# Norm factors made on all partitions by one fp32 matmul and GpSimd's power, in an encoder block on eight cores

**Trace summary.** One profiled execution on the slowest core, in us unless ns is written; L12 is line 12 of the kernel. 1 busy time (PEld: TensorE's weight loads), 2 busy tenths in 40 slices (PEclk: granted clock), 3 DMA queues, 4 the chain that ended last, 5 costly groups with the idle time before them and its releaser, 6 DMA issues.

```text
span 2930.4 us, 65237 instructions; the slowest of 8 cores (2897.3 to 2930.4 us)
## 1 busy us (share of the span) xinstructions
PE 2746.1 (94%) x23456; PEld 1328.2 (45%) x23456; DVE 1131.8 (39%) x1675; ACT 2247.7 (77%) x2556; POOL 393.3 (13%) x368
## 2 busy tenths in 40 slices
PE   3888989999999999999999999999999999999887
PEld 2674444444444444444444444444444544444333
DVE  5984456443333422222243222243222333323543
ACT  2566988899999998888788888878999988783111
POOL 2450222044333400000000000000000000000000
PEclk8777999999999999999999999999999999999899
DMA  6673442456665433333554433464212244533554
GB/s 166 206 256 101 95 113 58 109 126 135 141 150 140 107 108 110 106 107 90 146 139 103 115 111 111 118 167 131 70 57 57 79 132 122 168 112 105 147 147 130
DMA packets 163237, 358.31 MB, mean 122 GB/s; under 512 B 21680, under 2 KB 58864, under 8 KB 153648
## 3 DMA queue, kind: packets, MB, share of 16 engines
q1 hardware_dynamic: 153904, 308.66, 35.6%
q0 software_dynamic: 9024, 45.48, 8.7%
HBM read 342.90 MB, written 68.30 MB: 140 GB/s over the span
## 4 chain that ended last, share of the span: by engine, by line
PE 81%; DVE 6%; DMA 5%; issue 4%; ACT 3%; SPq 0%; POOL 0%; DVEq 0%; ACTq 0%; POOLq 0%
PE ps L1123 36%; PE ps L1036 10%; PE ps L1104 9%; PE ps L1021 8%; PE ps L1020 7%; PE ps L1035 5%; PE ps L1051 4%; ACT P L1190 1%; DMA xf<-x_T 1%; DVE xb L299 1%; DMA m_scr<-mr 1%; PE ps L197 1%; DMA rrep<-r_scr 1%; PE ps L190 1%; DMA lt<-m_scr 1%
## 5 line engine op out<-in xcount | busy, mean ns | idle before, releaser
L1190 ACT ACTIVATE P<-ps 128x1024 bf16<-128x1024 f32 x1676 | 1657.3, 1029 | 255.7 <-PE ps L1020 165.2
L1036 PE MATMUL ps<-P,VA 64*128 64x512 bf16 x3356 | 822.8, 378 | 4.2 <-DVE o L1245 4.1
L1035 PE MATMUL ps<-P,vb 64*128 64x512 bf16 x3348 | 822.1, 378 | 0.8 <-DVE o L1245 0.8
L1123 PE MATMUL ps<-yT,W 64*128 64x512 bf16 x2128 | 546.4, 377 | 2.1 <-DVE acc L1371 1.2
L1021 PE MATMUL ps<-qc,KA 64*128 64x512 bf16 x2048 | 415.6, 379 | 23.7 <-ACT P L1190 13.4
L1020 PE MATMUL ps<-qc,kb 64*128 64x512 bf16 x2048 | 405.3, 378 | 12.5 <-ACT P L1190 6.9
L1190 ACT ACTIVATE oaT<-ps 128x1024 bf16<-128x1024 f32 x372 | 375.1, 1029 | 50.4 <-PE ps L1020 32.6
L1036 PEld LDWEIGHTS ps<-P,VA 64*128 64x128 bf16 x3356 | 278.0, 94 | 96.8 <-issue 18.1
L1123 PEld LDWEIGHTS ps<-yT,W 64*128 64x128 bf16 x2128 | 191.1, 94 | 232.2 <-issue 52.8
L1035 PEld LDWEIGHTS ps<-P,vb 64*128 64x128 bf16 x3348 | 270.6, 94 | 56.3 <-issue 20.2
L1123 PE MATMUL ps<-aT,W 64*128 64x512 bf16 x1120 | 289.1, 378 | 2.1 <-DMA W<-w_scr 2.1
(11 more groups left out here) (210 smaller groups left out, 3072.3 us busy)
## 6 DMA issues: line engine op xcount, KB each, us to landing
W<-w_scr SPq DMA_DIRECT2D x352, 256.0 KB, 3.2
kb<-k_scr SPq DMA_DIRECT2D x128, 256.0 KB, 3.0
vb<-v_scr SPq DMA_DIRECT2D x128, 256.0 KB, 3.8
kxf<-x_T SPq DMA_DIRECT2D x14, 2048.0 KB, 17.7
w_scr<-w_all POOLq DMA_DIRECT2D x100, 256.0 KB, 6.6
xf<-x_T SPq DMA_DIRECT2D x16, 1024.0 KB, 9.6
oaT<-x_T SPq DMA_DIRECT2D x16, 1024.0 KB, 10.9
ktb<-tab_b SPq DMA_DIRECT2D x16, 512.0 KB, 7.5
```

The lines of the kernel that those rows point to most:

```text
L1035: return p.e.matmul(out, lhsT=f.vb[i % 4][r, (kt % 8) * 128:(kt % 8 + 1) * 128], rhs=rhs, start=start, stop=stop)
L1036: return p.e.matmul(out, lhsT=g.VA[r, kt, 64 * m:64 * m + 128], rhs=rhs, start=start, stop=stop)
L1123: ins = p.e.matmul(bank_ap(g, it.bank), lhsT=lhsT, rhs=rhs, start=start, stop=last)
L1190: a.e.activation(out=f.P[n % RP][:], in_=g.PS[n % 2][:], func=AF.Exp, scale=0.125).then_inc(f.a_p, 1)
```

**Starting point.**

| what | value |
|---|---|
| median of 3 runs | 2951.94 us (2934.03 to 3175.07) |
| the profiled execution's own time | 2931.47 us |
| span of its slowest core (core 7) | 2930.4 us |
| busy, PE / ACT / DVE / POOL | 2746.1 / 2247.7 / 1131.8 / 393.3 us |
| 1100 to 1300 us: PE / ACT busy, clock | 199.21 / 171.98 of 200 us, 1.00 |
| 1700 to 1900 us: PE / ACT busy, clock | 199.11 / 167.57 of 200 us, 1.00 |
| 2700 to 2800 us: PE / DVE busy, clock | 73.96 / 52.26 of 100 us, 0.86 |
| 2860 to 2931 us: PE / DVE busy, clock | 55.52 / 22.88 of 71 us, 0.92 |
| PE waits for VectorE's products kt, 230 to 640 us | 6.4 and 5.3 us |

**Computes.**

```python
def rms_norm(x, g):
    xf = x.astype(jnp.float32)
    y = xf * lax.rsqrt(jnp.mean(xf * xf, axis=-1, keepdims=True) + NORM_EPS)
    return (y * g.astype(jnp.float32)).astype(x.dtype)
# D_MODEL 1024, BATCH 2, SEQ 8192, DEPTH 1, D_FF 2816
h = rms_norm(x, norm_mix)
aq, ak, av, bq, bk, bv, ga, gb = split_cols(h @ w_in)
# branch A: 8 query heads over 2 key/value heads of 64, q and k normed, axial rotary
oa = gqa_attention(aq, ak, av)
# branch B: 4 heads of two softmaxes, rotary
ob = diff_attention(bq, bk, bv, lam)          # (p0 - lam * p1) @ v, 128 wide
ob = rms_norm(ob, subln_b) * (1.0 - lambda_init)
y = sigmoid(ga) * (oa @ w_proj_a) + sigmoid(gb) * (ob @ w_proj_b)
x = x + y @ w_out
h = rms_norm(x, norm_ffn)
x = x + (silu(h @ w_gate_ffn) * (h @ w_up_ffn)) @ w_down_ffn
return rms_norm(x, norm_final)
```

**Change tried.** Before, the sum over partitions puts the 512 token sums into 4 columns; GpSimd raises 128x4 values to the power -0.5, stores them to DRAM, waits, and reads them back on all partitions. Now one fp32 matmul with a matrix of ones gives each sum on all partitions, ScalarE scales all 512 columns, and GpSimd's power over 512 columns writes the factors where VectorE reads them. The denominators of branch B (L2, RL) still go through DRAM. The FFN norm of the fourth query block is made on ScalarE by logarithm and exponential, as the final norm of that block already is. In the plan, values of a key block come before its keys in the first block, a block ends with the later of its two last items, first loads of weights come one slot earlier and two a slot, several distances (MS, YB, GT, NL, H, OUT) are set anew, and `late` moves the use of a factor back when two powers lie close together.

```diff
-        values = [Item("VB", (b - 1, t), 8, 0) for t in range(4)] if b else []
+        values = [Item("VB", (b - 1 if b else 0, t), 8, 0) for t in range(4)] if b != 1 else []
...
-    return 20 if i == 1 else plan.at[("QB", (i - 1, 3))].last + 3
+    return 22 if i == 1 else plan.at[("QB", (i - 1, 3))].last + 5
+
+
+def block_end(plan, b):
+
+    ends = [plan.at.get(("VB", (b, 3))), plan.at.get(("KY", (b, 1)))]
+    return None if any(x is None or x.last is None for x in ends) else max(x.last for x in ends)
...
-        return 4 if key[0] < 2 else after("VB", (key[0] - 2, 3), 16)
+        end = block_end(plan, key[0] - 2) if key[0] >= 2 else None
+        return 4 if key[0] < 2 else None if end is None else end + 16
     if k == "QA":
-        return xn_slot(plan, key[0]) + 12 if key[1] == 0 else after("QB", (key[0], key[1] - 1), 1)
+        return xn_slot(plan, key[0]) + 14 if key[1] == 0 else after("QB", (key[0], key[1] - 1), 1)
...
-        return after("MS", CHUNKS.index(("B", 3, key[0])), 12)
+        return after("MS", CHUNKS.index(("B", 3, key[0])), 12 if key[0] < 3 else 9)
     if k == "WO":
         return after("YB", (key[0], 7), 3)
     if k == "GT" and key[1] == 0:
-        return after("NF", (key[0],), 19)
+        return after("NF", (key[0],), 16 if key[0] < 3 else 4)
...
-        for c in [c for c in BCH if ("L2", c) in plan.at and plan.at[("L2", c)].last is not None and plan.at[("L2", c)].last + 22 == s]:
+        for c in [c for c in BCH if ("L2", c) in plan.at and plan.at[("L2", c)].last is not None and plan.at[("L2", c)].last + (12 if c == NCH - 1 else 22) == s]:
...
-                if it is not None and it.last is not None and s == it.last + (4 if s > FULL + 8 else 6):
+                if it is not None and it.last is not None and s == it.last + (10 if (kind, qc) == ("DN", 2) else 4 if s > FULL + 8 else 6):
...
+    if qc == 3:
+        return e + 3 + c
     if e + 12 >= FULL:
         return e + 8 + c
-    return e + 12 + (c if kind == "NF" and qc < 2 else 2 * c)
+    return e + 9 + (c if kind == "NF" and qc < 2 else 2 * c)
...
+    late, free = {}, 0
+    for it in sorted((it for it in at.values() if it.kind in ("L2", "MS") or it.kind in ("NF", "NL") and it.key[0] < 3), key=lambda it: it.last):
+        late[it] = max(0, free - it.last - 3)
+        free = max(free, it.last + 3) + (8 if it.last < FULL else 5)
...
-            for part, d in enumerate((10, 11, 12, 14)):
-                dve[e + d].append((f"D{part}", it))
+            for part, d in enumerate((10, 11, 12, 14) if key < NCH - 1 else (7, 8, 9, 10)):
+                dve[e + d + late.get(it, 0)].append((f"D{part}", it))
...
-            dve[e + 10].append(("OB", it))
+            dve[e + (10 if key < NCH - 1 else 7) + late.get(it, 0)].append(("OB", it))
...
-            pool[e + 3].append(("RR", it))
+            if it.key[0] < 3:
+                pool[e + 3].append(("RR", it))
             for c in range(8):
-                dve[norm_slot(kind, it.key[0], e, c)].append(("H", (it.key[0], c)))
+                dve[norm_slot(kind, it.key[0], e, c) + late.get(it, 0)].append(("H", (it.key[0], c)))
...
-        sp[W1 + 16 * i].append(("XG", i))
+        sp[W0 + 16 * i].append(("XG", i))
...
-        s = W0 + p if p < 4 else pv_slot(BSTEPS[8 * (p - 4) + 7]) + 2
-        sp[max(s, W0)].append(("PC", p))
+        s = W0 + 4 + 2 * p if p < 4 else pv_slot(BSTEPS[8 * (p - 4) + 7]) + 2
+        sp[max(s, W0 + 4)].append(("PC", p))
...
-        sp[W1 + i if i < RW else at[WS[i - RW][1]].last + 1].append(("W", i))
+        sp[W0 + i // 2 if i < RW else at[WS[i - RW][1]].last + 1].append(("W", i))
...
+TRIPS = [("WO", 0), ("DN", 0), ("WO", 1), ("WO", 2), ("DN", 1), ("DN", 2)]
...
-            for i in range(4):
-                ins = p.e.matmul(out[:, i:i + 1], lhsT=f.o2[:, i * 128:(i + 1) * 128], rhs=g.ones_f[:, 0:1], start=True, stop=True)
-            ins.then_inc(f.p_ms, 1)
+            p.e.matmul(out, lhsT=g.ones_f[:], rhs=f.o2[:], start=True, stop=True).then_inc(f.p_ms, 1)
         else:
             p.wait_ge(g.w.v_ss[it.kind == "NL"], 8 * (it.key[0] + 1))
-            if it.kind == "NL" and it.key[0] == 3:
-                p.e.matmul(out, lhsT=g.ones_f[:], rhs=g.w.ss[1][:], start=True, stop=True).then_inc(f.p_nl, 1)
-                continue
-            for i in range(4):
-                ins = p.e.matmul(out[:, i:i + 1], lhsT=g.w.ss[it.kind == "NL"][:, i * 128:(i + 1) * 128], rhs=g.ones_f[:, 0:1], start=True, stop=True)
-            ins.then_inc(done_sem(f, it.kind), 1)
+            p.e.matmul(out, lhsT=g.ones_f[:], rhs=g.w.ss[it.kind == "NL"][:], start=True, stop=True).then_inc(done_sem(f, it.kind), 1)
...
-                a.e.activation(out=g.w.mq[:], in_=B[:, 0:4], func=AF.Copy, scale=1.0 / 128, bias=EPS).then_inc(f.a_ms, 1)
+                a.wait_ge(g.w.o_rr, norms_before(it))
+                a.e.activation(out=g.w.rq[:], in_=B, func=AF.Copy, scale=1.0 / 128, bias=EPS).then_inc(f.a_ms, 1)
...
-                if not nf and it.key[0] == 3:
-                    a.wait_ge(g.w.v_out, 24)
+                if it.key[0] == 3:
+                    a.wait_ge(g.w.v_out, 16 if nf else 24)
                     a.done(a.e.activation(out=g.w.rr[:], in_=B, func=AF.Ln, scale=1.0 / D, bias=g.eps_t[:, 0:1]))
-                    a.e.activation(out=g.w.rr[:], in_=g.w.rr[:], func=AF.Exp, scale=-0.5).then_inc(f.a_nl, 1)
+                    a.e.activation(out=g.w.rr[:], in_=g.w.rr[:], func=AF.Exp, scale=-0.5).then_inc(f.a_nf if nf else f.a_nl, 1)
                     continue
-                a.wait_ge(g.w.o_rr, NORMS.index(("WO" if nf else "DN", it.key[0])))
-                a.e.activation(out=g.w.rq[:], in_=B[:, 0:4], func=AF.Copy, scale=1.0 / D, bias=EPS).then_inc(f.a_nf if nf else f.a_nl, 1)
+                a.wait_ge(g.w.o_rr, norms_before(it))
+                a.wait_ge(f.o_ms, sum(1 for (kind, key), x in PLAN.at.items() if kind == "MS" and x.last < it.last))
+                a.e.activation(out=g.w.rq[:], in_=B, func=AF.Copy, scale=1.0 / D, bias=EPS).then_inc(f.a_nf if nf else f.a_nl, 1)
...
+                if what == "H" and qc == 3:
+                    v.wait_ge(f.a_nf, 4)
+                    v.wait_ge(f.v_wo, 32)
+                    v.wait_ge(f.p_wo, 32)
+                    v.e.scalar_tensor_tensor(out=w.yT[:, cc, :], in0=w.x2[X2[qc]][:, cc, :], scalar=g.gains[:, 8 + cc:9 + cc], in1=w.rr[:], op0=ALU.mult, op1=ALU.mult).then_inc(w.v_h, 1)
+                    continue
...
-                v.wait_ge(w.d_rr, 16 * (NORMS.index(("WO" if what == "H" else "DN", qc)) + 1))
+                v.wait_ge(w.o_rr, TRIPS.index(("WO" if what == "H" else "DN", qc)) + 1)
...
-                v.wait_ge(g.w.d_lm, 16 * it.n)
+                v.wait_ge(f.o_ms, it.n)
...
-                v.e.scalar_tensor_tensor(out=by_tile(f.obT[qc % 2][:, j, :]), in0=by_tile(f.o1[:]), scalar=g.cst[:, 5:6], in1=by_query(f.lm, 0, 4), op0=ALU.mult, op1=ALU.mult).then_inc(f.v_fin, 1)
+                v.e.scalar_tensor_tensor(out=f.obT[qc % 2][:, j, :], in0=f.o1[:], scalar=g.cst[:, 5:6], in1=f.lm, op0=ALU.mult, op1=ALU.mult).then_inc(f.v_fin, 1)
...
-                pool.e.tensor_tensor(out=g.w.mr[:], in0=g.w.mq[:], in1=g.half_n[:], op=ALU.pow).then_inc(f.o_ms, 1)
-                pool.wait_ge(f.o_ms, i.n)
-                pool.e.dma_start(out=g.m_scr.ap()[i.n - 1], in_=g.w.mr[:]).then_inc(g.w.d_trip, 16)
-                g.w.trips += 1
-                pool.wait_ge(g.w.d_trip, 16 * g.w.trips)
                 pool.wait_ge(f.v_fin, i.key)
                 pool.wait_ge(f.v_dd, i.n)
-                pool.e.dma_start(out=f.lm, in_=bass.AP(g.m_scr, (i.n - 1) * 512, [[0, 128], [1, 512]])).then_inc(g.w.d_lm, 16)
+                pool.e.tensor_tensor(out=f.lm, in0=g.w.rq[:], in1=free4(g.half_n[:, 0:1], [(0, 512)]), op=ALU.pow).then_inc(f.o_ms, 1)
...
-                pool.e.tensor_tensor(out=w.rp[:], in0=w.rq[:], in1=g.half_n[:], op=ALU.pow).then_inc(w.o_rr, 1)
-                pool.wait_ge(w.o_rr, n + 1)
-                pool.e.dma_start(out=g.r2_scr.ap()[n], in_=w.rp[:]).then_inc(w.d_trip, 16)
-                w.trips += 1
-                pool.wait_ge(w.d_trip, 16 * w.trips)
                 if n:
-                    before, q = NORMS[n - 1]
+                    before, q = NORMS[NORMS.index(TRIPS[n]) - 1]
                     pool.wait_ge(w.v_h if before == "WO" else w.v_out, 8 * (q + 1))
-                pool.e.dma_start(out=w.rr[:], in_=bass.AP(g.r2_scr, n * 512, [[0, 128], [1, 512]])).then_inc(w.d_rr, 16)
+                pool.e.tensor_tensor(out=w.rr[:], in0=w.rq[:], in1=free4(g.half_n[:, 0:1], [(0, 512)]), op=ALU.pow).then_inc(w.o_rr, 1)
```

More of the change, by code:

```diff
@@ L774, in build_slots @@
             for c in range(8):
-                x = norm_slot(kind, it.key[0], e, c)
+                x = norm_slot(kind, it.key[0], e, c) + late.get(it, 0)
                 dve[x].append(("OUT", (it.key[0], c)))
@@ L783, in build_slots @@
     for b in range(16):
-        s = 0 if b < 2 else done("VB", (b - 2, 3)) + 1
```

(37 more changed lines are left out.)

**Effect.** The edit cost 51.6% of the run time.

The changed kernel takes 4460.97 us (median of 4 runs) against 2944.55 us for the kernel before: ratio 1.516, 95% interval 1.506 to 1.525. It is 1516 us slower.

The account below looks back on a forecast made before the run. The prediction took TensorE to bound nearly all of the attention, with gains mostly at the end. Its terms, 19 + 4 + 5 + 5 - 1 = 32 us off about 2945 us, gave 2913 us, range 2885 to 2948.

Parts of the forecast that it names:

- the 7 to 9 us of the forecast: GpSimd's power over 512 columns: estimated at 7 to 9 us, since the new schedule keeps 8 slots between two powers.
- the trip through DRAM: Old way to a factor: 1.76 and 4.46 us of DMA, about 8.5 us with the power and the issues.
- a wash: Factor's way: power over 512 columns, 7 to 9 us, against about 8.5 us for the old way, so little gained.
- The prediction's strongest other way: Power takes 15 us or more, VectorE then TensorE stop behind 22 factors, 4 us each: about 3010 us; slower by over 2%: 0.06.
- TensorE was the limit of the attention: Nearly all of the attention: TensorE works 199 of 200 us, hiding a factor's way unless VectorE stops in order behind it.
- 19 us of waits: End of the kernel: 19 of 25 us in three long TensorE waits (10.4, 8.9 and 5.3 us) taken back.
- 4 us of clock: End of the kernel, 2700 to 2800 us: 4 us of matmuls at the lower clock, 0.86, taken back.
- 5 for the first key blocks: First key blocks: reordered key/value blocks and earlier weight loads spare some of two waits of about 6 us, 5 us off.
- 5 for the earlier gates: After each FFN norm: three slots fewer before the gates, 5 us off.
- less 1 for the wider reads: ScalarE's wider read adds 0.5 us to each of some 22 factors, off the limit: 0 to 2 us lost, 1 counted.

**Why the prediction was wrong.**

The forecast was 2913 us, 32 us faster; the kernel took 4461 us, 1516 us slower. **The cause is one term: GpSimd's power over 512 columns takes 82 us, not the 7 to 9 us of the forecast, and it stands 22 times in a chain that VectorE and then TensorE wait for.** With nothing but the operation changed, power to product in the same places, the same kernel took 2879.7 us; the product took 1.07 us.

**Where the step failed.** The forecast priced the power over 512 columns at 7 to 9 us, against 8.5 us for the trip through DRAM, and called that a wash. The 7 to 9 us were read off the new plan, which keeps 8 slots between two powers. A distance in a plan is a wish, not a duration. The trace of the kernel before had a duration: 1.11 us on average for 4 columns. Taken by the column that bounds 512 columns at 1.11 / 4 x 512 = 142 us; taken as all fixed cost it is near the 1.64 us of a plain GpSimd pass over 512. The range had to span both, and the forecast stayed near the low end. Three measured points lie on a line: 1.04 us for 4 columns (the median), 41.15 us for 256, 81.95 us for 512, that is (81.95 - 41.15) / 256 = 0.159 us a column and 0.4 us fixed. It stayed 82 us with an exponent tile read densely in place of one column read with stride 0.

The "GPSIMD Engine Reference" of the Trainium skill (§3.1) has 4497 ns for a `tensor_tensor` add over 2048 fp32 columns, by an estimate from it 1.1 us over 512. The product of this case, 1.07 us, agrees; the power is 77 times that, so such a figure prices a simple operation only.

**How 82 us become 73 of waiting, and 1589 in all.** The prediction's strongest other way had the mechanism: a long power, VectorE stopped in order, TensorE behind it. It put the power at 15 us or more and the loss at 4 us each. In the trace of the changed kernel VectorE waits 1604.7 us at 22 places, 73 us each, which is 82 less the 9 us that the plan had kept. TensorE stops some 10 us into a wait, since VectorE no longer empties its banks. Between the run with products and the kernel after, on the slowest core of each, TensorE's idle time grew from 145.8 to 1655.3 us, 1509.5 us, and its busy time by 79.5 us (2733.0 to 2812.5): together the whole 1589 us. The busy time grew as the clock fell: in a close-up of the first power it was 1.00 in the 10 us ahead of it, 0.59 on average in the 70 us of waiting and 0.70 in the 10 us after the restart; over the whole core it was 0.976 with products and 0.804 with powers.

With the power on 256 of the 512 columns the kernel took 3579.7 us, 881 us less for 22 x 40.8 = 897 us less of power. At both widths that is time lost nearly one for one, and at both the power is longer than the distance kept for it.

**Not VectorE alone, GpSimd's list too.** In another run the 22 factors were products, and behind each stood a power over 256 columns of other data, 41 us long, which nobody awaits. Its cores took 2992 to 3081 us: stores of denominators and products for other norms stood behind the powers in GpSimd's list. With such powers only behind the 16 mean squares, cores 4 to 7 took 2897 to 2910 us. The queue in GpSimd had been expected to cost nothing; the first of these two runs shows that it can cost over 100 us. In the kernel after it cost the denominators next to nothing: VectorE waited 23.6 us for them, beside 22.7 us with products. There VectorE itself stood still during a power and asked for the next denominators only after it: before 14 of their 16 stores GpSimd had been idle for 30 us or more. Where two powers follow each other, ScalarE waited too, 77.7 and 76.8 us, at the same time as VectorE.

**What the forecast had right, hidden under the power.** TensorE was the limit of the attention, and the end had waits to win. From the last exponential to the end, core 1 took 268.3 us in the kernel before and 240.5 us with products: 27.8 us, where 19 us of waits and 4 us of clock were forecast. TensorE's idle time there fell by 20 us and its busy time by 8 us, at a clock of 0.97 where it had been 0.92. The attention itself, first exponential to last, went from 2407.6 to 2388.2 us: 19.4 us, where 9 were forecast: 5 for the first key blocks, 5 for the earlier gates, less 1 for the wider reads. The waits of the first key blocks (TensorE for the products kt, core 1) fell from 12.4 to 4.9 us; which part of the plan gave the rest was not taken apart. That products make wrong factors does not matter for this: in the kernel before, products over its 4 columns changed nothing (2930 us). What the forecast had wrong is that the power and the trip are a wash: 82 us stand against 8.5 us.

**What to carry to other kernels.**

Before an operation known only at 4 columns is put over 512, bound its time by the column and by the call; where the two differ nearly a hundredfold, the range must hold both, and one timed instruction settles it. A small piece of work that goes through memory (here 4 columns and 8.5 us with the trip) can be far cheaper than the same work done on all partitions to save the trip, above all where the trip is hidden. Where engines work their lists in order, as here, the loss was the duration less the distance kept, times the number of uses, and it can also fall on whatever stands behind in the list of the engine that does the slow work. The kernel after makes two of its norm factors on ScalarE, over the same 512 columns: 1.28 us for loading a table, 0.69 us for the logarithm and 0.63 us for the exponential. Whether ScalarE could take the other 22 beside its exponentials was not run.

**What the runs showed of the hardware.**

GpSimd's fp32 power costs 0.159 us a column of 128 partitions (41.15 us for 256 columns, 81.95 us for 512); a product over 512 columns is 77 times faster (1.07 us).

GpSimd, busy with a power that reads and writes SBUF, did not hold up VectorE's passes that read two SBUF operands. In the run with 16 unawaited powers, one power runs from 1447.84 us (41.15 us) and VectorE's sums of two SBUF tiles run inside it at their usual length (core 7):

```profile
1447.84 41.15 POOL L1501 TENSOR_TENSOR junk<-rs_tok,half_n 128x256 f32<-128x256 f32 x1
...
1460.94 0.69 DVE L1437 TENSOR_TENSOR yT<-aT,tb 128x512 bf16<-128x512 f32 x1
...
1464.77 0.69 DVE L1437 TENSOR_TENSOR yT<-aT,tb 128x512 bf16<-128x512 f32 x1
...
1469.29 0.69 DVE L1437 TENSOR_TENSOR yT<-aT,tb 128x512 bf16<-128x512 f32 x1
```

All 8 such sums of this block fall inside that power, 0.69 us each, with no wait before them. "SBUF — State Buffer" of the Trainium skill (SBUF: two separate sides) says that a GpSimd operation that reads SBUF and a VectorE pass with two SBUF inputs exclude each other for the whole instruction. By that the first sum would have waited until 1489 us, and unawaited powers would have cost VectorE up to 41 us each time; here the measurement decides, and this instruction did not do so.
